# Attention probabilities turned by DVE squares and DMA in place of TensorE transposes, in a two-layer encoder trunk

### What is the reference?

```python
def chunked_relpos_attention(q, k, v, rel_bias):          # group A: 16 heads, chunks of 64
    s = jnp.einsum('bcqhd,bckhd->bhcqk', qc, kb).astype(jnp.float32) * (Dh ** -0.5)
    ...
    s = jnp.where(valid[None, None, :, None, :], s + bias[None, :, None], -1e30)
    p = jax.nn.softmax(s, axis=-1).astype(v.dtype)
    return jnp.einsum('bhcqk,bckhd->bcqhd', p, vb).reshape(B_, S, H * Dh)

def sliding_window_gqa_sinks(q, k, v, sinks):             # group B: 16 heads, 2 KV heads, sinks
    ...
    p = jax.nn.softmax(jnp.concatenate([s, sink], axis=-1), axis=-1)[..., :-1].astype(v.dtype)
    return jnp.einsum('bkgcqj,bcjkd->bcqkgd', p, vb).reshape(B_, S, H * Dh)

def attention_layer(...):
    ...
    return jnp.concatenate([o_a, o_b], axis=-1) @ w_out

def memory_cross_attention(h, memn, wq, wkv, qn, kn, wo):
    k, v = jnp.split(memn @ wkv, [XA_W], axis=-1)          # memn @ wkv of both layers: the memory units
    ...
```

### What was edited?

The transposes go to DVE, which turns each 32x32 square in place (`V.transpose` works by squares), and to 16 transfers per group on POOL, which carry square row b, column a to row a, column b. `p_turned` and `probsT` are single buffers. DVE's normalisation of group g + 1 and its turn move ahead of `outputs(g)`. Each iteration has two memory units, where one stood, ahead of the values, and one fewer behind them; the first three units of the output projection go ahead of the last values, and the weights are stored in that order. The projection's loop of two passes is unrolled.

```diff
-            BETWEEN.append([[f], [f + 1], list(range(f + 2, f + n))])
+            BETWEEN.append([[f], list(range(f + 1, min(f + 3, f + n))), list(range(f + 3, f + n))])
-        KEYS_TURNED = {1: 0, 6: 1}
+        KEYS_TURNED = {2: 0, 6: 1}
 # TensorE
-            def turn(g):
-                pb = probs[:, g % 2, :]
-                pe.wait_ge(prob_ready, g + 1)
-                if g:
-                    pe.wait_ge(pT_act, g)
-                    pe.wait_ge(o_done, g)
-                for o in range(4):
-                    for e, src in enumerate((8 + o, 2 * o, 2 * o + 1)):
-                        n = 3 * o + e
-                        last = nc.tensor.transpose(ps[:, 3 + n // 4, (n % 4) * P:(n % 4 + 1) * P], pb[:, src * P:(src + 1) * P],
-                                                   ident[:, :])
-                last.then_inc(pT_ps, 1)
             def values(g):
-                pe.wait_ge(pT_act, g + 1)
+                pe.wait_ge(pT_in, 16 * 16 * (g + 1))
+                if g:
+                    pe.wait_ge(o_done, g)
...
-                                                probsT[:, o + 2 * kt * P:o + (2 + kt) * P],
+                                                probsT[:, :, o + 2 * kt:o + 2 + kt, :].rearrange("p a n i -> p n a i"),
...
-                turn(g)
                 for f in after_turn:
                     mem_unit(f)
+                if g == 7:
+                    for pos in range(3):
+                        out_unit(pos)
                 values(g)
 # ACT
-                transposed(g)
                 if g < 7:
                     exps(g + 1)
 # DVE
+            def turn(g):
+                pb = probs[:, g % 2, :]
+                dve.wait_ge(prob_ready, g + 1)
+                if g:
+                    dve.wait_ge(pT_in, 16 * 16 * g)
+                for e in range(3):
+                    src = pb[:, 0:2 * COLS].rearrange("p (o e c) -> p o e c", o=4, e=2)[:, :, e - 1, :] if e else \
+                        pb[:, 2 * COLS:].rearrange("p (o c) -> p o c", o=4)
+                    V.transpose(p_turned.rearrange("p b (o e) i -> p e o b i", e=3)[:, e, :, :, :],
+                                src.rearrange("p o (b j) -> p o b j", j=SQ)).then_inc(pz_ready, 1)
...
             normalise(0)
+            turn(0)
             for g in range(8):
...
-                for f in after_turn:
+                split_next(after_turn[0])
+                if g < 7:
+                    normalise(g + 1)
+                    turn(g + 1)
+                for f in after_turn[1:]:
                     split_next(f)
...
                 outputs(g)
-                if g < 7:
-                    normalise(g + 1)
 # POOL
+            def prob_moves(g):
+                pool.wait_ge(pz_ready, 3 * (g + 1))
+                if g:
+                    pool.wait_ge(o_ps, g)
+                for b in range(4):
+                    for a in range(4):
+                        pool.dma_start(probsT[SQ * b:SQ * b + SQ, a, :, :].rearrange("p n i -> p (n i)"),
+                                       p_turned[SQ * a:SQ * a + SQ, b, :, :].rearrange("p n i -> p (n i)")).then_inc(pT_in, 16)
             load_bias(1)
+            prob_moves(0)
             load_bias(2)
+            load_bias(3)
+            prob_moves(1)
             pow_head(len(NORMED), TT * XA_HEADS)
-            load_bias(3)
+            for g in range(2, 6):
+                prob_moves(g)
             pow_head(len(NORMED) + 1, TT * XA_HEADS)
+            for g in range(6, 8):
+                prob_moves(g)
```

More of the change, by code:

```diff
@@ L50 @@
 N_REC = 16 * U_BLOCK
+OUT0_ORDER = [(0, 0), (0, 1), (0, 2), (1, 0), (1, 1), (1, 2), (0, 3), (1, 3)]
 OUT1_ORDER = [(0, 0), (0, 1), (0, 2), (1, 0), (1, 1), (1, 2), (2, 0), (2, 1), (2, 2), (0, 3), (1, 3), (2, 3)]
@@ L186, in trunk @@
         probs = at("probs", XG, [2, 3 * COLS])
-        probsT = at("probsT", XG + 12288, [3 * COLS])
+        probsT = at("probsT", XG + 12288, [4, 12, SQ])
+        p_turned = at("p_turned", XG + 24576 + 2048, [4, 12, SQ])
         bv2 = at("bv2", XG + 24576, [TT, B_KV_HEADS, 2, HEAD_DIM])
@@ L243, in trunk @@
         exp_done, prob_ready, bv2_ready = sem("exp_done"), sem("prob_ready"), sem("bv2_ready")
-        pT_ps, pT_act, o_ps, o_done = sem("pT_ps"), sem("pT_act"), sem("o_ps"), sem("o_done")
+        pz_ready, pT_in, o_ps, o_done = sem("pz_ready"), sem("pT_in"), sem("o_ps"), sem("o_done")
         o_hi = sem("o_hi")
@@ L596, in block_done @@
         def block_done(name, b0, pos):
-            if name == "out1" and b0 == 0 and pos < len(OUT1_ORDER):
-                q, u = OUT1_ORDER[pos]
+            order = {"out0": OUT0_ORDER, "out1": OUT1_ORDER}.get(name, ())
+            if b0 == 0 and pos < len(order):
+                q, u = order[pos]
                 return q if u == UNITS[name] - 1 else None
@@ L698, in scores, with values @@
                 last.then_inc(s_ps, 1)
-            def turn(g):
-                pb = probs[:, g % 2, :]
-                pe.wait_ge(prob_ready, g + 1)
+            def values(g):
+                pe.wait_ge(pT_in, 16 * 16 * (g + 1))
                 if g:
-                    pe.wait_ge(pT_act, g)
                     pe.wait_ge(o_done, g)
-                for o in range(4):
-                    for e, src in enumerate((8 + o, 2 * o, 2 * o + 1)):
-                        n = 3 * o + e
-                        last = nc.tensor.transpose(ps[:, 3 + n // 4, (n % 4) * P:(n % 4 + 1) * P], pb[:, src * P:(src + 1) * P],
-                                                   ident[:, :])
-                last.then_inc(pT_ps, 1)
-            def values(g):
-                pe.wait_ge(pT_act, g + 1)
                 if g == 4:
@@ L721, in values @@
                 for j in range(4):
-                    o, pair = 3 * head_of(j) * P, 2 * g + j // 2
+                    o, pair = 3 * head_of(j), 2 * g + j // 2
                     for kt in range(TT):
@@ L740, in turn_keys, with out_unit @@
                 last.then_inc(yT_ps, 1)
+            def out_unit(pos):
+                q, u = OUT0_ORDER[pos] if pos < 8 else (pos // U_BLOCK, pos % U_BLOCK)
+                if u == 0:
+                    pe.wait_ge(proj_free, fblock["out0"] + q + 1)
+                pair_unit(pe, first["out0"] + pos, 4 * (u % 2), o_hl[u // 2], 2 * (q % 2), u == 0, u == U_BLOCK - 1,
+                          ready=lambda k: k % 2 or pe.wait_ge(o_done, 4 * (u // 2) + k // 2 + 1))
             mem_unit(0)
@@ L751, in _ @@
                     mem_unit(f)
-                turn(g)
                 for f in after_turn:
                     mem_unit(f)
+                if g == 7:
+                    for pos in range(3):
+                        out_unit(pos)
                 values(g)
+                if g in KEYS_TURNED:
+                    turn_keys(KEYS_TURNED[g], g)
                 for f in after_values:
-                    if f == after_values[-1] and g in KEYS_TURNED:
-                        turn_keys(KEYS_TURNED[g], g)
                     mem_unit(f)
@@ L786, in out_section @@
                         blocks(i, range(4))
[L788 to L796, removed]
             def cross_attention(l):
@@ L971, in rec_section @@
                     gate_block(i)
-            attention_out()
+            for pos in range(3, N_OUT):
+                out_unit(pos)
             cross_attention(0)
@@ L1105, in exps @@
                 last.then_inc(exp_done, 1)
-            def transposed(g):
-                act.wait_ge(pT_ps, g + 1)
-                if g:
-                    act.wait_ge(o_ps, g)
-                A(probsT[:, :], flat(ps[:, 3:6, :]), ACT.Copy).then_inc(pT_act, 1)
             def outputs_hi(g):
@@ L1141, in _ @@
                 outputs_hi(g)
+                if g in KEYS_TURNED:
+                    keys_turned(KEYS_TURNED[g])
                 for f in after_values:
-                    if f == after_values[-1] and g in KEYS_TURNED:
-                        keys_turned(KEYS_TURNED[g])
                     split_next(f)
@@ L1170, in body @@
                             A(flat(x_sq[name][:, part:part + 2, :]), tiles_at(xT, 2 * (b0 + q), 2, i, 8), ACT.Square).then_inc(xsq_ready, 1)
-                if name in ("out1", "down0"):
+                if name in ("out0", "out1", "down0"):
                     body(None, c0, 0)
@@ L1531, in softmax @@
                 if g >= 2:
-                    dve.wait_ge(pT_ps, g - 1)
+                    dve.wait_ge(pz_ready, 3 * (g - 1))
                 s = HEAD_DIM ** -0.5
@@ L1600, in _ @@
                 if g == 7:
-                    dve.wait_ge(pT_act, 8)
                     dve.wait_ge(yT_done, len(NORMED) + 2)
@@ L2111, in _stream @@
              blocks(w_in[:, 3 * A_W:4 * A_W], 2, COLS), blocks(w_in[:, 2 * A_W:3 * A_W], 2, COLS),
-             blocks(a["xa_wkv"][0], 2, COLS), blocks(a["xa_wkv"][1], 2, COLS), blocks(a["att_w_out"][0], 4, 2 * P)]
+             blocks(a["xa_wkv"][0], 2, COLS), blocks(a["xa_wkv"][1], 2, COLS)]
```

(2 more changed lines are left out.)

### Where does the old version spend its time?

One profiled execution on the slowest core, in us unless ns is written; L12 is line 12 of the kernel. 1 busy time (PEld: TensorE's weight loads), 2 busy tenths in 40 slices (PEclk: granted clock), 3 DMA queues, 4 the chain that ended last, 5 costly groups with the idle time before them and its releaser, 6 DMA issues.

```text
span 2275.5 us, 34723 instructions
## 1 busy us (share of the span) xinstructions
PE 2268.0 (100%) x11416; PEld 1925.2 (85%) x11416; DVE 1492.7 (66%) x1808; ACT 1269.1 (56%) x1663; POOL 582.0 (26%) x963
## 2 busy tenths in 40 slices
PE   9999999999999999999999999999999999999999
PEld 7888888988888888888888888898888888888887
DVE  6766766576767767665556778658767767665443
ACT  6655664565655556554444777556655655554333
POOL 1720001234344343320000000215434344340000
PEclk9999999999999999999999999999999999999999
DMA  8656435547677776765555555636867776775554
GB/s 278 211 190 204 134 122 183 176 152 222 214 222 217 218 223 211 226 199 192 186 189 183 183 193 170 201 130 213 251 222 219 216 221 212 221 222 193 193 194 166
DMA packets 142240, 453.62 MB, mean 199 GB/s; under 512 B 25120, under 2 KB 26016, under 8 KB 142160
## 3 DMA queue, kind: packets, MB, share of 16 engines
q1 hardware_dynamic: 117696, 420.40, 57.5%
q0 software_dynamic: 24320, 32.08, 4.7%
q10 hardware_dynamic: 144, 0.06, 0.0%
HBM read 423.73 MB, written 2.10 MB: 187 GB/s over the span
## 4 chain that ended last, share of the span: by engine, by line
PE 99%; ACT 0%; DVE 0%; issue 0%; DMA 0%; SPq 0%; ACTq 0%
PE ps L409 43%; PE ps L414 21%; PE ps L367 18%; PE ps L371 9%; PE ps L352 2%; PE ps L388 2%; PE ps L726 1%; PE ps L950 1%; PE ps L712 0%; PE ps L806 0%; PE ps L695 0%; PE ps L634 0%; PE ps L688 0%; PE ps L827 0%; DMA xT<-in_x_t 0%
## 5 line engine op out<-in xcount | busy, mean ns | idle before, releaser
L340 DVE TENSOR_TENSOR w_lo<-raw,w_hi 128x1024 fp32r<-128x1024 f32 x788 | 973.5, 1238 | 713.9 <-ACT w_hi L334 711.2
L334 ACT ACTIVATE w_hi<-raw 128x1024 fp32r<-128x1024 f32 x787 | 830.7, 1059 | 859.1 <-PE ps L414 607.3
L409 PE MATMUL ps<-w_hi,xg_hl 128*128 128x512 f32 (+1 forms) x3392 | 832.3, 388 | 0.9 <-DVE xg_hl L1404 0.9
L409 PEld LDWEIGHTS ps<-w_hi,xg_hl 128*128 128x128 f32 x3392 | 631.6, 188 | 130.0 <-DVE xg_hl L1404 1.3
L414 PE MATMUL ps<-w_lo,xg_hl 128*128 128x512 f32 (+1 forms) x1696 | 449.4, 387 | 0.0
L414 PEld LDWEIGHTS ps<-w_lo,xg_hl 128*128 128x128 f32 x1696 | 316.4, 188 | 65.3 <-DVE w_lo L340 0.4
L2038 POOL DMA_DIRECT2D u_t<-z_t x704 | 346.5, 500 | 2.8 <-issue 2.8
L367 PE MATMUL ps<-a_hl,w_hi 128*128 128x512 f32 x960 | 301.5, 395 | 0.0
L409 PE MATMUL ps<-w_hi,a_hl 128*128 128x512 f32 x952 | 238.1, 392 | 0.3 <-ACT vmem L1080 0.2
L371 PEld LDWEIGHTS ps<-a_hl,w_lo 128*128 128x128 f32 x960 | 180.3, 188 | 42.6
L409 PEld LDWEIGHTS ps<-w_hi,a_hl 128*128 128x128 f32 x952 | 176.7, 188 | 37.5 <-issue 0.7
(11 more groups left out here) (209 smaller groups left out, 1754.7 us busy)
## 6 DMA issues: line engine op xcount, KB each, us to landing
raw<-in_w_stream SPq DMA_DIRECT2D x787, 512.0 KB, 4.0
u_t<-z_t POOLq DMA_DIRECT2D x704, 34.0 KB, 3.4
bias<-in_rel_bias POOLq DMA_DIRECT2D x4, 768.0 KB, 5.8
memT<-in_mem_t POOLq DMA_DIRECT2D x4, 512.0 KB, 6.9
gate_w<-in_gate_w POOLq DMA_DIRECT2D x4, 512.0 KB, 3.8
x_tok<-x_turned SPq DMA_DIRECT2D x16, 128.0 KB, 4.6
out_t<-x_tok SPq DMA_DIRECT2D x8, 256.0 KB, 4.2
xT<-in_x_t SPq DMA_DIRECT2D x2, 512.0 KB, 7.2
```

The costliest lines, as they stand in the source:

```text
L334: nc.scalar.activation(w_hi[:, s, :], raw[:, s, :], ACT.Copy).then_inc(hi_done, 1)
L340: nc.vector.tensor_tensor(w_lo[:, s, :], raw[:, s, :], w_hi[:, s, :].bitcast(F), ALU.subtract).then_inc(lo_done, 1)
L409: nc.tensor.matmul(ps[:, bank + tt, 0:n], a[:, k0 + k, tt * P:tt * P + P], w_hi[:, s, k * n:k * n + n], start=start and k == 0 and q == 0, ...
```

### What were the times without the change?

| what | us |
|---|---|
| time, median of 3 runs (2277.11 to 2279.22) | 2278.05 |
| profiled execution, its own time | 2277.17 |
| its span | 2275.5 |
| TensorE busy in the span | 2268.0 (100%) |
| DVE, ACT, POOL busy | 1492.7, 1269.1, 582.0 |
| share of TensorE in the chain that ended last | 99% |
| bias tile on POOL's queue, from issue to landing | 5.8 |
| one attention group on TensorE, scores to scores (266.29 to 283.52) | 17.2 |
| one memory unit on TensorE (263.48 to 266.37) | 2.9 |
| softmax of a group of B on DVE, mask to negated maximum (268.78 to 272.81) | 4.0 |
| exponentials of that group on ACT (274.15 to 277.79) | 3.6 |

### What happened to the run time?

Run time went up by 0.66%.

| | before | after |
|---|---|---|
| time, median us (lowest to highest) | 2277.83 (2277.11 to 2279.22) | 2291.86 (2291.41 to 2296.44) |
| ratio, 95% interval | | 1.0066 (1.0054 to 1.0078) |
| profiled execution, its own time | 2277.17 | 2291.54 |
| its span | 2275.5 | 2289.8 |
| TensorE busy | 2268.0 | 2263.9 |

The kernel is 14.0 us slower. The last row is the difference of two start times in the trace, 311.2 and 325.5 us: all 14.3 us of it arise in this stretch.

The account below looks back on a forecast made before the run. The prediction took TensorE to bound the kernel, busy for the whole span. Waits of 27 us (8, 5 and some 14) less 11.9 us of transposes gave +15 us: 2293 us, with 2279 to 2308 holding it 8 times in 10.

Parts of the forecast that it names:

- 27 us of waits ahead of the values: TensorE's forecast waits: about 8 us in group 0, 5 in group 1, some 14 in later groups; less 11.9 us gives +15.
- The change takes 11.9 us of transposes off TensorE: On TensorE: 96 transposes, 11.9 us busy, go away, and nothing else of its work.
- Group 0 has no slack, so TensorE waits 8 us for a chain of 14 us: Group 0: turn 2.1 us, issue 7.9, landing 3.9, together 14; two memory units cover 5.8, leaving about 8 us wait.
- Group 1 waits 5 us, since its transfers are issued behind two bias loads: Group 1: landing to landing about 13 - 3.9 + 12 = 21 us against TensorE's 15.7, so 5 us more.
- DVE and ACT run in series, 18 us per group against 15.7, and cost 14 us in groups 2 to 6: Later groups: 18 us between softmaxes against 15.7 or 13; 2 to 3 us in each of four groups, 5 in group 6.
- A lower clock could add a little: On TensorE after the waits: a lower granted clock could add a little; no size given.
- The other side, 2274 us, if all but group 0 were hidden: POOL's chain and DVE's series hide except in group 0: 2278 - 11.9 + 8 = 2274 us; faster had chance 0.11.

### Why the time came out as forecast, and which terms did not

The main cause of the 14.0 us: the turn by DVE and POOL makes TensorE, the engine that bounds the kernel, wait longer (14.4 us ahead of the values) than the transposes took (11.9 us), and then work at a lower clock for a while, and three units of the output projection placed ahead of the last values add waits of their own. With the transposes alone put back on TensorE the kernel took 2284.0 us, so the turn costs 7.9 us net; with those three units also put behind the values it took 2277.5 us, the time before, so they cost 6.4 us while TensorE turns. The forecast of 2293 us met the 2291.9 us measured, but its sum is not what happened: it had 27 us of waits ahead of the values and nothing else, and there were 14.4 us of them, 5.8 us of lower clock and 4.5 us of waits that it did not name. That these 24.7 us come close to the 27 is in part luck.

- *The change takes 11.9 us of transposes off TensorE.* Right: its busy time fell by 4.1 us in all. Of the 7.8 us that came back, the lower clock accounts for 5.8, and 2.0 are not assigned.
- *Group 0 has no slack, so TensorE waits 8 us for a chain of 14 us.* Right in mechanism: it waited 6.3 us. From the first turn to the values it was 12.0 us, as POOL starts issuing 2.2 us after the turn's start, issues for 7.8 us, and the last transfer lands 2.0 us later instead of 3.9.
- *Group 1 waits 5 us, since its transfers are issued behind two bias loads.* The step was mis-sized. POOL does issue them behind the second load (238.6 us, though the turn was done at 233.5), and the values came 20.1 us after those of group 0, against 21 forecast; the two loads took 10.4 us where 13 were reckoned. Group 0's values, at the lower clock, took 5.1 us in place of 2.8, which filled part of that time, and 1.7 us of wait were left.
- *DVE and ACT run in series, 18 us per group against 15.7, and cost 14 us in groups 2 to 6.* The series is there: the turns came 17.1 to 18.5 us apart from group 2 on. But only three groups waited, 1.4, 2.9 and 2.0 us, 6.4 us in all. This is the step that failed most. The lower clock lengthened TensorE's own work (4.5 and 4.2 us for the values of groups 4 and 6), so part of the series was probably paid as slow work and not as waiting; no run tests that. That the series is a limit of its own shows when the transfers are cut to a quarter: the waits ahead of the values fell to 1.8 us, yet 13.5 us of waits stood at other places, most of it behind ACT and DVE, the lower clock cost some 8 us in place of 6 by an estimate from the trace, and the time was 2291.4 us. With the turn also moved ahead of the weight splits it was 2283.3 us.
- *A lower clock could add a little.* It added 5.8 us where it fell: behind waits of 6.3, 2.9 and 2.0 us the granted clock was at half, and the values took 5.1, 4.5 and 4.2 us; in a run with TensorE kept busy they all took 2.78. It need not all be added to the end, since slow work can take the place of waiting, as the times of group 1 suggest. The Trainium skill (TensorE: Matmul & The Clock Gate, "HAM oscillation — how this bites in real kernels") tells of a kernel that starts each piece of work at the lower clock after waiting for data; the trace agrees for these three waits, and shows none of it behind waits of 1.4, 1.7 and 2.5 us, nor behind one of 2.9 us when DVE turned ahead of its weight splits.
- *Not forecast: the output projection.* Its first three units ran ahead of the last values. The first waits 2.5 us, because DVE frees the banks only behind a weight split whose slot TensorE has just left. The units behind the last values wait 2.0 us: ACT makes no split while it waits for these values, so the splits for them come late. Both waits come from the new program order.
- *The other side, 2274 us, if all but group 0 were hidden.* It did not come about: groups 1, 3, 4 and 6 waited as well.

The Trainium skill (VectorE: DVE Perf Modes, "Rules for kernel authors") advises TensorE for a full 128x128 transpose when its result may go to PSUM, and DVE for squares of 32. The traces agree on the first: before the change twelve transposes took 1.5 us of TensorE and ACT's copy of them out of PSUM another 1.5 us, against 12.0 and 14.7 us from turn to values in groups 0 and 4. No run here compares the two on squares of 32.

What stays open: 1.5 us of the 14.3 in the trace; how much of the loss the lower clock alone caused, since the run that kept TensorE busy overfilled the waits and took 2299.5 us; and whether the values of the last group would wait if the output projection came behind them while DVE turns; that was not tried.

### What carries over to other kernels?

Work moved off the engine that bounds is a gain only if its replacement fits into the time that engine has between producer and consumer; add up turn, issue and landing, and the engines that the new order puts in series, for each group, the first one above all. Where two limits stand close together, an experiment that removes one can show little (here 0.4 us of the time, 1.9 us of the trace, for three quarters of the transfers left out); remove both before calling either harmless. Units moved ahead of a wait must be checked for what frees their banks and what fills their slots in the other engines' program order.

### What did the runs show of the hardware?

- Transfers of 48 KB from SBUF to SBUF on POOL's queue took 1.7 to 5.2 us to land, 3.1 in the median, and 0.49 us each to issue, 7.8 us for sixteen. The Trainium skill (DMA: Bandwidth & Descriptors, "Anatomy of one DMA — SWDGE (gpsimd) path") puts the fixed part of one transfer at about 2.0 us; the shortest landing here is a little below that, the median and the longest are above it.
- DVE's transpose of 128x512 values in float32 took 0.67 us in the median, and reading its result in runs of 32 left TensorE's values at 2.78 us a group.
- The half clock followed a wait of 2.0 us ahead of the values of group 6, and not one of 2.5 us at the output projection 13 us later. Behind the 2.0 us wait at the output projection the clock was full in the change, and 0.57 over the next 4 us when the transposes were back on TensorE. The length of the wait alone did not decide it.
